# Weight ring of half tiles, weights stationary for the row and output products, and a new order of the first and the attention stage

**Trace summary.** One profiled execution on the slowest core, in us unless ns is written; L12 is line 12 of the kernel. 1 busy time (PEld: TensorE's weight loads), 2 busy tenths in 40 slices (PEclk: granted clock), 3 DMA queues, 4 the chain that ended last, 5 costly groups with the idle time before them and its releaser, 6 DMA issues.

```text
span 766.1 us, 6973 instructions; the slowest of 8 cores (732.6 to 766.1 us)
## 1 busy us (share of the span) xinstructions
PE 628.9 (82%) x2834; PEld 368.5 (48%) x2834; DVE 329.7 (43%) x531; ACT 99.7 (13%) x242; POOL 97.7 (13%) x127
## 2 busy tenths in 40 slices
PE   2108999949888879979989699988769579978997
PEld 0006867617676656644465475765313234334332
DVE  1003453101131031275499997939804485452001
ACT  0000511201000001021131002101112102111000
POOL 5300000530000700000300500100200000170000
PEclk9999999969999899998999899999959789996999
DMA  8993568644766999440837379567594233485791
GB/s 223 323 339 130 201 219 286 202 130 185 283 245 265 311 184 256 175 165 12 267 112 250 81 260 327 191 272 276 166 342 173 94 126 110 166 270 144 264 307 60
DMA packets 27263, 160.76 MB, mean 210 GB/s; under 512 B 4767, under 2 KB 5087, under 8 KB 10799
## 3 DMA queue, kind: packets, MB, share of 16 engines
q1 hardware_dynamic: 19872, 139.78, 52.0%
q0 software_dynamic: 6352, 19.27, 10.1%
q10 hardware_dynamic: 1008, 1.27, 0.8%
HBM read 159.00 MB, written 4.14 MB: 213 GB/s over the span
## 4 chain that ended last, share of the span: by engine, by line
PE 59%; DMA 16%; DVE 13%; another core or an unknown queue 7%; POOL 2%; issue 1%; ACT 1%; SPq 0%; ACTq 0%; DVEq 0%
DMA ring<-in_stream 11%; PE bank L667 10%; PE bank L751 10%; PE bank L768 9%; PE bank L618 8%; PE bank L1129 7%; DMA raw<-in_pool_cmp,idx 5%; DVE wrk L1678 3%; DVE st L1677 3%; DVE rs L1630 2%; POOL raw L476 2%; PE bank L792 2%; PE bank L577 2%; PE bank L1017 1%
## 5 line engine op out<-in xcount | busy, mean ns | idle before, releaser
L768 PE MATMUL bank<-ring,hO 128*68 128x512 f32 (+1 forms) x256 | 118.7, 608 | 7.8 <-ACT qtm L1322 7.8
L667 PE MATMUL bank<-hT,ring 128*128 128x258 f32 x448 | 108.4, 401 | 15.9 <-DMA ring<-in_stream 11.2
L751 PE MATMUL bank<-hT,ring 128*128 128x258 f32 x448 | 106.5, 395 | 4.6 <-DMA ring<-in_stream 4.6
L667 PEld LDWEIGHTS bank<-hT,ring 128*128 128x128 f32 x448 | 88.3, 200 | 35.4 <-DMA ring<-in_stream 15.2
L751 PEld LDWEIGHTS bank<-hT,ring 128*128 128x128 f32 x448 | 87.1, 197 | 26.6 <-DMA ring<-in_stream 6.8
L618 PE MATMUL bank<-xt,ring 128*128 128x256 f32 x256 | 59.1, 391 | 35.9 <-DVE xt L1519 35.9
L577 PE MATMUL bank<-ring,cpad 128*32 128x512 f32 x384 | 57.3, 661 | 35.0 <-DMA ring<-in_stream 29.8
L1677 DVE MAX8 st<-wrk 16x8 f32<-16x2052 f32 x32 | 73.2, 2288 | 1.1
L618 PEld LDWEIGHTS bank<-xt,ring 128*128 128x128 f32 x256 | 49.6, 196 | 48.1 <-DVE xt L1519 37.6
L1678 DVE MATCH_REPLACE8 wrk<-st,wrk 16x2052 f32<-16x2052 f32 x32 | 72.6, 2270 | 0.0
L768 PEld LDWEIGHTS bank<-ring,hO 128*68 128x68 f32 (+1 forms) x256 | 36.0, 145 | 72.8 <-issue 71.8
(11 more groups left out here) (350 smaller groups left out, 569.0 us busy)
## 6 DMA issues: line engine op xcount, KB each, us to landing
ring<-in_stream SPq DMA_DIRECT2D x123, 1024.0 KB
hT<-in_xT SPq DMA_DIRECT2D x4, 1032.0 KB, 33.0
ring<-in_stream SPq DMA_DIRECT2D x4, 896.0 KB
ring<-in_stream SPq DMA_DIRECT2D x2, 994.0 KB
bias_repeated<-bias_rows POOLq DMA_DIRECT2D x1, 1728.0 KB, 33.7
bias<-bias_repeated POOLq DMA_DIRECT2D x12, 128.0 KB, 6.4
out_win_old<-in_win_rows POOLq DMA_DIRECT2D x1, 1016.0 KB, 8.2
xres<-in_x_own POOLq DMA_DIRECT2D x1, 544.0 KB, 11.1
```

Of the source, the lines that this page charges most:

```text
L667: last = mm(bank[b0 + f][:, 0:HALF], w[:, c0 + x * P:c0 + (x + 1) * P], hT3[:, 4 * q + x, halves[f]], start=(x == 0), stop=(x == 3))
L751: last = mm(bank[b0 + f][:, 0:HALF], w[:, k * P:(k + 1) * P], hT3[:, k, halves[f]], start=(k == 0), stop=(k == KD - 1))
L768: last = mm(b[0:n, 0:512], hO3[:, k, NB - n:NB], w[:, x * 512:(x + 1) * 512], start=(k == 0), stop=(k == KD - 1))
```

**Old kernel.**

| | us |
|---|---|
| median of 3 runs | 765.71 |
| all runs | 765.65, 765.71, 819.61 |
| the profiled execution | 767.87 |
| its span, slowest core (the fastest core: 732.6) | 766.1 |
| TensorE matmul busy, share of the span | 628.9, 82% |
| TensorE weight load busy (overlaps) | 368.5, 48% |
| VectorE busy | 329.7, 43% |
| DMA moved | 160.76 MB, mean 210 GB/s |
| granted TensorE clock of that core, share of full | 0.935 |

**Task.**

```python
mod = silu(c) @ w_ada + b_ada; shift, scale, gate = split(mod)
h = rms_norm(x, norm_g) * (1 + scale) + shift
(a_q, a_kv, a_gate, a_silu, b_in, b_silu, c_q, c_kv, c_iq, c_ik, c_iw, c_silu) = split(h @ w_in)
o_a = nsa_core(...)      # compressed blocks + top-16 selected blocks + sliding window, gated, 8 heads
o_b = pool_mix(b_in)     # trailing means over 2, 4, 8, 16 rows
o_c = dsa_core(...)      # the top 256 of 2052 keys, by a relu indexer, 4 heads
mixed = concat(o_a * silu(a_silu), o_b * silu(b_silu), o_c * silu(c_silu))
y = x + gate * (mixed @ w_out)
# samples read 2048 past rows from 16 pages of a cache (page_table); their keys and values are
# compressed by an MLP: hid = gelu(sum over 32 taps of x @ w1[tap]); k_cmp, v_cmp = hid @ w2
```

**Change tried.** The ring's tiles become 128 x 1024 (512 KB) and there are at least 10 of them. The stream, and with it TensorE's program, is cut anew: eight parts for each modulation, row and output chunk, and a modulation half-chunk between every two key blocks. The loads of `x` wait until three of four groups of the gathered pages are in. For row and output chunks the 128 x 128 weight blocks are stationary and the 68 (or 84) rows move, so the results come out turned; `turn_rows` and its copies go, the norms of the queries are summed by a product with ones, and the gate stays in columns (`gate_rows` goes, `ada_sum` is used). The output is stored turned and is turned back on the host. In the attention stage the sample's products are issued ahead of the prompt's, and the sample's value products stand among the last row tiles.

```diff
-SLOT = 2048
+SLOT = 1024
...
+HALF_STEPS = [(g, q, h) for q in range(4) for g in range(2) for h in range(2)]
...
+    order = ada(0, 0, 1) + w1(0, 0, 1, 2, 3, 4) + ada(0, 2) + w1(0, 5) + ada(0, 3) + w1(0, 6) + ada(0, 4) + w1(0, 7) + ada(0, 5, 6)
+    order += w1(1, 0) + ada(0, 7) + w1(1, 1) + ada(1, 0, 1) + w1(1, 2) + ada(1, 2, 3) + w1(1, 3) + ada(1, 4, 5) + w1(1, 4) + ada(1, 6, 7)
+    order += w1(1, 5) + ada(2, 0) + w1(1, 6) + ada(2, 1) + w1(1, 7) + ada(2, 2, 3)
+    for s in range(16):
+        order += kq(s)
+        if s < 11:
+            i, h = (s + 5) // 2, (s + 1) % 2
+            order += ada(i, *range(4 * h, 4 * h + 4))
+        if s == 12:
+            order += [("iq", i, 0) for i in range(len(IQ_K))]
+    order += row(0) + late(0) + row(1) + late(1) + row(2)
+    order += late(2, 0) + w1p(0, 1, 2, 3) + late(2, 1) + w1p(4, 5, 6, 7) + late(3, 0) + w1p(8, 9, 10, 11) + late(3, 1) + w1p(12, 13, 14, 15) + row(3)
+    order += late(4, 0) + ada(8, 0, 1, 2, 3, 4) + late(4, 1) + ada(8, 5, 6, 7) + late(5, 0) + ada(9) + late(5, 1) + ada(10, 0, 1, 2, 3)
+    order += late(6, 0) + ada(10, 4, 5, 6, 7) + late(6, 1) + ada(11)
+    for c in range(4, 8):
+        order += row(c)
+    order += [("out", n, q) for n in range(4) for q in range(8)]
     return order
...
-X_AFTER = 8
+X_AFTER = 10
...
             for n, key in enumerate(order):
                 if n == X_AFTER:
+                    sp.wait_ge(s_cmp[2], 64)
                     for g in range(4):
                         sp.dma_start(hT3[:, 4 * g:4 * g + 4, :], I["xT"][:, 4 * g:4 * g + 4, :]).then_inc(s_x[g], 16)
...
-            pool.wait_ge(w_used, used("w1", 1, 3))
-            pool.dma_start(bada[64:65, 0:D], I["b_gate"]).then_inc(s_bada, 16)
-            pool.wait_ge(w_used, used("kq", 0, 2))
+            for t in range(DT):
+                if t == 0:
+                    pool.wait_ge(w_used, used("w1", 1, 7))
+                pool.dma_start(wrk[8 * t:8 * t + AH, 0:LS], bass.AP(d_rows.tensor, d_rows.offset + 3 - t, [[XL, AH], [1, LS]])).then_inc(s_sa, 16)
...
-                    for x in range(4):
-                        k, r = 4 * q + x, 32 * x
-                        last = mm(b[r:r + 32, 0:512], cpad[:, 32 * k:32 * k + 32], w[:, x * 512:(x + 1) * 512], start=(q == 0), stop=(q == 3), tile_position=(0, r))
+                    for x in range(2):
+                        k = 2 * q + x
+                        r = 32 * (k % 4)
+                        last = mm(b[r:r + 32, 0:512], cpad[:, 32 * k:32 * k + 32], w[:, x * 512:(x + 1) * 512], start=(k < 4), stop=(k >= 12), tile_position=(0, r))
                     done(last)
...
-                for x in range(4):
-                    k = 4 * q + x
-                    last = mm(b[0:n, 0:512], hO3[:, k, NB - n:NB], w[:, x * 512:(x + 1) * 512], start=(k == 0), stop=(k == KD - 1))
+                for x in range(2):
+                    k = 2 * q + x
+                    for y in range(4):
+                        last = mm(b[:, y * n:(y + 1) * n], w[:, x * 512 + y * P:x * 512 + (y + 1) * P], hO3[:, k, NB - n:NB], start=(k == 0 and y == 0), stop=(k == KD - 1 and y == 3))
                 done(last)
...
-            def turn_rows(c, free):
-                pe.wait_ge(rc_a, c + 1)
-                n = NB if ROW_CHUNKS[c][0] == "bin" else NR
-                b = bank[5 if c < 4 else 2]
-                for x in range(4):
-                    last = tr(b[:, x * n:(x + 1) * n], qtm[c % 2][0:n, x * P:(x + 1) * P], con[0:n, 0:n])
-                last.then_inc(rt_ps, 1)
+            def query_sum(c):
+                pe.wait_ge(rc_sq, c + 1)
+                if c:
+                    pe.wait_ge(rc_std, c)
+                else:
+                    pe.wait_ge(vc_ok, 1)
+                mm(bank[5][:, 0:4 * NR], ones, mpart[:, 0:4 * NR], start=True, stop=True).then_inc(rc_sum, 1)
...
-            def gate_rows(n):
-                pe.wait_ge(ad_ev, 9 + n)
-                if n == 0:
-                    pe.wait_ge(s_bada, 16)
-                    pe.wait_ge(pl_m, 1)
-                else:
-                    pe.wait_ge(gt_ev, n)
-                mm(bank[5][0:NR, 0:512], con[:, K_SELB:K_SELB + NR], mpart[:, :], start=True, stop=False)
-                mm(bank[5][0:NR, 0:512], con[64:65, K_ONE:K_ONE + NR], bada[64:65, 512 * n:512 * n + 512], start=False, stop=True).then_inc(gt_ps, 1)
...
+            key_half(0, {1: [(sample_values,)]})
+            ada(2, bank[6], 4, 5, 6, 7)
+            key_half(1, {0: [(ada_sum, 2)]})
+            ada(3, bank[6], 0, 1, 2, 3)
+            key_half(2, {})
+            ada(3, bank[6], 4, 5, 6, 7)
+            key_half(3, {0: [(ada_sum, 3)]})
...
+            key_half(12, {})
             index_rows()
-            key_quarter(1, 3, {0: [(turn_index_rows,)], 1: [(spread_small,)], 2: [(prompt_dots, 0)]})
...
             row_tile(0, 1)
             sample_sum(3)
             sample_dots(4)
+            row_tile(0, 2)
+            row_tile(0, 3)
             sample_sum(4)
+            row_tile(0, 4)
+            prompt_dots(0)
+            row_tile(0, 5)
+            prompt_dots(1)
+            row_tile(0, 6)
+            prompt_dots(2)
+            row_tile(0, 7)
+            prompt_dots(3)
+            late_half(0, 0, {2: [(query_sum, 0)]})
+            late_half(0, 1, {4: [(norm_sum, 0)]})
...
+            sample_first()
+            sample_pages()
+            pool_product()
+            rows(4, 0, 1, 2, 3, 4)
+            qk(0)
+            rows(4, 5)
+            block_sums()
+            rows(4, 6, 7)
+            qk(1)
+            rows(5, 0, 1)
+            turn_p(0)
+            rows(5, 2, 3)
+            qk(2)
+            rows(5, 4)
+            pv(0)
+            rows(5, 5)
+            turn_p(1)
+            rows(5, 6, 7)
+            qk(3)
+            rows(6, 0)
+            pv(1)
+            rows(6, 1)
+            turn_p(2)
+            rows(6, 2)
+            qk(4)
+            rows(6, 3)
+            pv(2)
+            turn_window()
+            rows(6, 4)
+            turn_p(3)
+            rows(6, 5)
+            qk(5)
+            rows(6, 6)
+            pv(3)
+            turn_pages()
+            rows(6, 7)
+            window_values()
+            turn_p(4)
+            rows(7, 0, 1)
+            pv(4)
+            page_values()
+            rows(7, 2, 3)
+            turn_p(5)
+            fold_values()
+            rows(7, 4, 5)
+            pv(5)
+            rows(7, 6, 7)
...
             for n in range(4):
                 if n >= 2:
                     pe.wait_ge(y_fin, n - 1)
-                for q in range(4):
+                for q in range(8):
+                    if (n, q) == (0, 6):
+                        pe.wait_ge(mx_ok, 2)
                     w = tile("out", n, q)
-                    for x in range(4):
-                        k = 4 * q + x
-                        last = mm(bank[6 + n % 2][0:NR, 0:512], mix3[:, k, :], w[:, x * 512:(x + 1) * 512], start=(k == 0), stop=(k == KD - 1))
+                    for x in range(2):
+                        k = 2 * q + x
+                        for y in range(4):
+                            last = mm(bank[n % 2][:, y * NR:(y + 1) * NR], w[:, x * 512 + y * P:x * 512 + (y + 1) * P], mix3[:, k, :], start=(k == 0 and y == 0), stop=(k == KD - 1 and y == 3))
                     done(last)
...
+            def square_queries(c):
+                act.wait_ge(w_used, used("row", c, 7))
+                if c:
+                    act.wait_ge(rc_sum, c)
+                else:
+                    act.wait_ge(ad_ps, 8)
+                A(mpart[:, 0:4 * NR], bank[4][:, 0:4 * NR], ACT.Square).then_inc(rc_sq, 1)
+            def query_std(c):
+                act.wait_ge(rc_sum, c + 1)
+                if c:
+                    act.wait_ge(rt_q, c)
+                A(rq[:, :], bank[5][:, 0:4 * NR], ACT.Sqrt, scale=1.0 / HD, bias=eps).then_inc(rc_std, 1)
...
+            def queries(c):
                 v.wait_ge(rc_std, c + 1)
-                V.reciprocal(st[0:NR, 32 + 4 * c:36 + 4 * c], st[0:NR, 16 + 4 * c:20 + 4 * c]).then_inc(rc_inv, 1)
-            def turned_queries(c):
-                v.wait_ge(rt_ps, c + 1)
-                b3 = bank[5][:, 0:4 * NR].rearrange("p (h t) -> p h t", t=NR)
+                link(V.reciprocal(rq[:, :], rq[:, :]))
+                b3 = bank[4][:, 0:4 * NR].rearrange("p (h t) -> p h t", t=NR)
+                r3 = v3(rq, "p (h t) -> p h t", t=NR)
+                def scaled(out, cols, g):
+                    return V.scalar_tensor_tensor(out=out, in0=b3[:, :, cols], scalar=vec[:, g:g + 1], in1=r3[:, :, cols], op0=ALU.mult, op1=ALU.mult)
                 if c < 2:
-                    V.tensor_scalar(v3(aqP, "p (h t) -> p h t", t=NQ)[:, 4 * c:4 * c + 4, :], b3[:, :, 0:NQ], vec[:, V_AQ:V_AQ + 1], None, ALU.mult)
-                    z = v3(zqA, "p (k t h) -> p k h t", k=2, h=AH)[:, c, 4 * c:4 * c + 4, :]
```

(104 more changed lines are left out.)

724 lines of the change are left out of this document (326 added, 398 removed).

**After the run.** New time over old: 0.945, so faster.

| | before | after |
|---|---|---|
| median, us | 765.68 (763.45 to 819.61, 4 runs) | 725.81 (723.01 to 734.81, 4 runs) |
| the profiled execution, us | 767.87 | 724.32 |
| span of the slowest core, us | 766.1 (core 7) | 722.5 (core 3) |
| span of the fastest core, us | 732.6 | 663.3 |

The ratio of the times is 0.945, 95% interval 0.941 to 0.949.

A forecast was written before the change was run, and what follows sets the result against it. TensorE was taken to bound the kernel nearly everywhere but at the start, busy 628.9 of 766.1 us. Gains 17 + 9 + 9 + 15 + 3 - 5 = 48 us, a little more if the clock holds better, gave 716 us, range 690 to 744.

The forecast's parts named there:

- the row stage: Row chunks: the transposes and the gate's broadcasts are gone, about 9 us net won.
- Start: Before compression: holding back x loads lets gathered pages land earlier, compression beginning near 43 us; 17 us won.
- Modulation and keys: 134 to 316 us: 26 us without matmul, mostly waits for ring tiles; smaller, evenly mixed tiles give back about 9 us.
- Row products: Row and output chunks, 192 slices: new form 0.84 us a slice against 0.86 in the old, so no change.
- The way to a slower kernel that the forecast named: Thousands of short products run a third more a slice or at lower clock: 54 us more, 785 us; slower, chance 0.08.
- Attention: 568 to 706 us: 22 us idle at clock 0.85; with the sample's chain among the row tiles, 15 us back.
- Output: At the output's start and end: 3 us back.
- The new norms on VectorE: Query norms, some 9 us beside VectorE's top rounds, may hold attention back: 5 us lost.

**Why the forecast time was right and its terms were not.**

The forecast was 716 us (690 to 744) and the kernel takes 725.8 us, from 765.7. The gain of 40 us against 48 came from other places than the sum put it in.

**The cause.** TensorE stands idle for less time. Between the slowest cores of the two profiled executions it is idle for 85.2 us instead of 137.2, and busy for 8.4 us more. Of the 52.0 us of idle time, 20.9 went ahead of the first compression product (which starts at 38.1 us instead of 61.2) and 24.4 in the two stages behind the first row product, which took 389.2 us and take 365.6; the key stage has 5.4 of the rest. In these two stages went the waits for ring tiles, for the turned sums of the row chunks and for VectorE; in their place stands one wait of 11.7 us for VectorE. On the four cores of a die that GpSimd's gathers do not disturb the two stages take 332.7 to 339.1 us, where they took 384.1 to 390.5. Two parts were shown by runs: without the hold on the loads of x the changed kernel took 736.1 us instead of 726.9, and in the kernel before, with the turning of the last four row chunks left out, attention fell by 12.5 us, to 117.4 to 121.6 us, and the kernel by some 9 us, to 758.1. 7.2 us of the stages' gain are products that only moved ahead of them, and 10.2 us are the gate's broadcasts, which are gone. The rest is put down to the sample's scores and page products, now ahead of the prompt's, with 24 us of VectorE's work moved ahead of attention (185.2 us of it there became 209.2); that no experiment isolated.

**Why 716 came near.** By the stages, the start gave 6 us more than its term and the row stage 6 us more. Compression took 4 us back, and the terms of the key stage, attention and the output were too high by 7, 1 and 3.5 us. That these nearly cancel is luck. So is the place of the total: the forecast knew nothing of gaps in the time of the gathers. The die without them went from 732.6 - 743.9 us to 663.3 - 670.6 us, a gain of some 70 us; the die with them, where the gaps grew, from 750.7 - 766.1 us to 697.5 - 722.5 us.

**Start, forecast 17 us.** The mechanism, gathers that share the DMA engines with weights and x, was right, and the start came 23 us earlier; compression then took 4.2 us more. The hold on x is worth 9 us: without it compression started at 45.8 to 52.5 us and the kernel took 736.1 us instead of 726.9. What such a start is worth hangs on what follows. On the kernel before the same hold, with x behind 5 MB of weights, started compression at 37.7 us and won nothing (773.4 us against 765.3). There six of eight cores ran compression at a granted clock near 0.81, which none did in the profiled execution of the kernel before, and the one core that kept 1.00 still lost the gain, most of it in the key stage. The Trainium skill, "TensorE: Matmul & The Clock Gate", Part 1, has a peak-current limit of 13/16 of the clock that comes once three cores of a die run dense products. 13/16 is 0.81, and the trace agrees in level, though it also shows a core of the same die that kept 1.00. Why the earlier start calls it up so often isn't settled.

**Modulation and keys, forecast 9 us: this step failed on the cores that set the time.** The stage took 176.1 us instead of 177.7 on the slowest core. The ring waits did go, from 15.8 us in the stage to none. On cores without gaps that left 0.9 us of idle time where there had been 9.8, which is the forecast 9 us; the stage stayed at 150.5 us (149.6 before) because 9.8 us more of products stand in it, 7.2 of them moved from behind the first row product. On the slowest core ScalarE stood still for 17.8 us and TensorE with it for 12.7 us, for the most part while GpSimd issued gathers, and the clock was at 0.50 when they went on. With plain loads in place of 48 gathers the stage took 150.5 to 150.8 us on all cores, and the best execution 679.6 us. Nor is the mixture of half chunks shown to be a gain: with whole modulation chunks again the kernel took 716.5 us (711.2 to 727.6), 10 us less.

**Row products, forecast no change: this step failed too.** The steady cost was nearly right: 3.52 us for 4 slices at full clock, 0.88 us a slice, where 0.84 to 0.86 was forecast. But with the old form put back for the row chunks alone the stage behind the first row product took 226.0 us on every core instead of 232.3 to 245.5, and the kernel 715.5 us (697.4 to 771.4), 11 us less. The way to a slower kernel that the forecast named, a lower granted clock under thousands of short products, is real. It needs a cause to fall first; then 68-column products can keep TensorE busy at 1.2 GHz. With the sample's value products put behind the last row tile the output began at the same moment and took 110.9 us instead of 60.6, and the kernel 792.0 us. In the kernel before, whose output products have 512 columns, the clock that fell at the same place was back within 5 us. "The default state is throttled, and activity releases the throttle," says the Trainium skill, "TensorE: Matmul & The Clock Gate", Part 1. By that sentence the clock should have come back in the output; it stayed at 0.50 through 107.7 us of busy time in 110.9 us, and the measurement decides. The new attention order, which runs row products right up to the output, is what makes the new form bearable.

**Attention, forecast 15 us:** 13.7 us on the slowest core, some 30 us on undisturbed ones; part of that is the cut, as the wait of 11.7 us for VectorE now stands ahead of it. **Output, forecast 3 us:** none, 60.0 to 60.5 us; TensorE is idle for 1.7 us less there and busy for 2.2 us more, with the products in the new form. **The new norms on VectorE, forecast a loss of 5 us:** the stage that holds them got 9.9 us shorter, since the gate's broadcasts (10.2 us of products), the turned queries, the ring waits (14.9 us, 10.3 of them among the last modulation chunk) and 7.2 us of indexer products went from it. TensorE does wait 11.7 us for VectorE at its end, not for the norms, but for the product that makes the gate, which stands behind the 32 rounds of the top 256.

**What to carry to other kernels.**

A form of product is to be priced at both clocks. In this case a weights-stationary form with 68 moving columns did well where nothing interrupted it, and 8 us of small products with 1 us of idle time ahead of a long stretch of it made 111 us of its 61. Look at every core's stages, not at the slowest core alone: the same program, 150.5 us on four cores and 176 us on another, points to a cause (here the gathers) that the chain of waits of one core calls "issue" or "another core". Where a stage is equally long on all cores whatever TensorE does in it, look for the engine that ends it (here VectorE). And a bundle of changes is worth undoing part by part when it is faster: with either of two parts of this one undone the kernel took 10 or 11 us less in the median.

**What the runs showed of the hardware.**

- 68-column float32 products with 128 x 128 weights held the granted clock at 1.00 when it was there, and when it had fallen left it at 0.50 for up to 107 us of unbroken work. 512-column products had it back within 5 us. Where four 258-column products stood among the 68-column ones, it was back 10 us after its fall on three cores (0, 5 and 7 of after) and stayed down for 28 us on core 3.
- While GpSimd issued indirect gathers (one every 1.2 us), cores of one die showed engines with nothing to wait for on their core standing still, ScalarE for 17.8 us, and TensorE issuing one product every 0.7 to 2.2 us for 16 us. Plain loads of as many bytes on the same queue did not do this in the one execution that was profiled.
- A granted clock of about 0.81 for 100 us and more appeared on up to six cores at once (a 256-column product 437 ns instead of 379 ns), in some executions of a program and not in others, and on some cores of a die while others kept 1.00.
